# Expert weights stored by partition in the host arrays, w1 and w3 loaded together

### Which function is being tuned?

```python
D_MODEL, D_EXPERT, N_EXPERTS, TOP_K, MOE_BLOCK = 1024, 512, 32, 2, 128

def run(z):                      # one block: tokens, gates, expert
    tb, gb, eb = z
    xb = x_pad[tb]
    hb = jax.nn.silu(xb @ w1[eb]) * (xb @ w3[eb])
    return (hb @ w2[eb]) * gb[:, None]

yb = lax.map(run, (slot_tok.reshape(nblk, MOE_BLOCK), slot_gate.reshape(nblk, MOE_BLOCK), blk_exp))
y = jnp.zeros((T + 1, D), yb.dtype).at[slot_tok].add(yb.reshape(P, D))
```

### Which lines change?

The host writes the expert weights in the order in which partitions take them: an array of w1 and w3 together, in which each partition of an expert has one run of 32 KB, and an array of w2, in which it has one of 16 KB. Before, the runs were 2 KB (w1, w3) and 4 KB (w2). w1 and w3 of an expert come in one load of 4 MB into one tile. Their semaphore counts 16 per pass in place of 32. The products are the same and in the same order.

```diff
--- before.py
+++ after.py
@@ -2033,7 +2033,7 @@
         def sem(name):
             return c.enter_context(nc.semaphore(name))
 
-        w1, w3, w2 = sb("w1", [P, 2, KT, FFN]), sb("w3", [P, 2, KT, FFN]), sb("w2", [P, 2, FFN // P, D])
+        w13, w2 = sb("w1_w3", [P, 2, KT, 2, FFN]), sb("w2", [P, 2, FFN // P, D])
         table = sb("slot_table", [P, MAX_BLOCKS + 2, 3], I32)
         tk, gt = sb("slots_to_gather", [P, 2, 3], I32), sb("slots_to_scatter", [P, 2, 3], I32)
         xg = sb("gathered", [P, 2, D])
@@ -2067,15 +2067,13 @@
                 for u in range(2):
 
                     sp.wait_ge(h_mm, 2 * i + u + 1)
-                    sp.dma_start(w1[:, u, :, :].rearrange("p k (o n) -> p o k n", o=1),
-                                 io["moe_w1"][:, ds(e[u], 1), :, :]).then_inc(w13_in[u], 16)
-                    sp.dma_start(w3[:, u, :, :].rearrange("p k (o n) -> p o k n", o=1),
-                                 io["moe_w3"][:, ds(e[u], 1), :, :]).then_inc(w13_in[u], 16)
+                    sp.dma_start(w13[:, u, :, :, :].rearrange("p k s (o n) -> p o (k s n)", o=1),
+                                 io["moe_w13"][:, ds(e[u], 1), :]).then_inc(w13_in[u], 16)
                 for u in range(2):
 
                     sp.wait_ge(y_mm, 4 * i + 2 * u + 2)
-                    sp.dma_start(w2[:, u, :, :].rearrange("p k (o n) -> p o k n", o=1),
-                                 io["moe_w2"][:, ds(e[u], 1), :, :]).then_inc(w2_in[u], 16)
+                    sp.dma_start(w2[:, u, :, :].rearrange("p k (o n) -> p o (k n)", o=1),
+                                 io["moe_w2"][:, ds(e[u], 1), :]).then_inc(w2_in[u], 16)
 
         @block.gpsimd
         def _(pool):
@@ -2132,13 +2130,13 @@
 
             def hidden(i, u):
                 pe.wait_ge(xT_c, 2 + 4 * i + 2 * u + 2)
-                pe.wait_ge(w13_in[u], 32 * i + 32)
+                pe.wait_ge(w13_in[u], 16 * i + 16)
 
                 pe.wait_ge(hid, 1 + 2 * i)
-                for z, w in enumerate((w1, w3)):
+                for z in range(2):
                     for n in range(FFN // P):
                         for k in range(KT):
-                            mm = nc.tensor.matmul(pH[:, u, z, P * n:P * n + P], w[:, u, k, P * n:P * n + P],
+                            mm = nc.tensor.matmul(pH[:, u, z, P * n:P * n + P], w13[:, u, k, z, P * n:P * n + P],
                                                   xT[:, u, k, :], start=k == 0, stop=k == KT - 1)
                 mm.then_inc(h_mm, 1)
 
@@ -2429,8 +2427,11 @@
     io["cache_mem_kT"] = give("cache_mem_kT", a["cache_mem_k"][0].transpose(0, 2, 1)).rearrange(
         "b (k p) m -> b p k m", p=P)
     io["cache_mem_v"] = give("cache_mem_v", a["cache_mem_v"][0]).rearrange("b (m p) n -> b p m n", p=P)
-    for n in ("w1", "w3", "w2"):
-        io["moe_" + n] = give("moe_" + n, a["moe_" + n][0]).rearrange("e (k p) n -> p e k n", p=P)
+    by_partition = lambda w: w.reshape(EXPERTS, -1, P, w.shape[-1]).transpose(0, 2, 1, 3)
+    w13 = np.stack([by_partition(a["moe_w1"][0]), by_partition(a["moe_w3"][0])], 3)
+    io["moe_w13"] = give("moe_w13", w13.reshape(EXPERTS, P, KT * 2 * FFN)).rearrange("e p x -> p e x")
+    io["moe_w2"] = give("moe_w2_", by_partition(a["moe_w2"][0]).reshape(EXPERTS, P, FFN // P * D)).rearrange(
+        "e p x -> p e x")
     io["h1"] = nc.dram_tensor("h1_rows", (T, D), F32, kind="Internal").ap()
     io["h2"] = nc.dram_tensor("h2_rows_and_zero", (T + 1, D), F32, kind="Internal").ap()
     io["y_rows"] = nc.dram_tensor("y_rows", (2 * T + SLOTS + 2 * P, D), F32, kind="Internal").ap()
```

### Where does the old version spend its time?

One profiled execution on the slowest core, in us unless ns is written; L12 is line 12 of the kernel. 1 busy time (PEld: TensorE's weight loads), 2 busy tenths in 40 slices (PEclk: granted clock), 3 DMA queues, 4 the chain that ended last, 5 costly groups with the idle time before them and its releaser, 6 DMA issues. The chain is left out here.

```text
span 3123.9 us, 45858 instructions
## 1 busy us (share of the span) xinstructions
PE 2384.4 (76%) x18856; PEld 1765.1 (57%) x18856; DVE 867.0 (28%) x1671; ACT 536.7 (17%) x1206; POOL 378.4 (12%) x468
## 2 busy tenths in 40 slices
PE   6688786888266666676877989878369999999940
PEld 4456463444255656563333767758158888888830
DVE  0321321000477777763120111210301111111125
ACT  0432431000133222320000121211000111001100
POOL 4000000000011112100230010110211100111025
PEclk9898788988588788897988999995579999999975
DMA  3210201111210000000624100013188999898934
GB/s 110 63 35 27 62 15 43 57 50 44 60 26 14 14 14 14 14 4 31 230 78 175 68 21 20 27 50 106 8 297 327 337 343 329 325 337 333 338 137 175
DMA packets 195633, 371.45 MB, mean 119 GB/s; under 512 B 23985, under 2 KB 83249, under 8 KB 194114
## 3 DMA queue, kind: packets, MB, share of 16 engines
q1 hardware_dynamic: 183394, 327.77, 29.4%
q0 software_dynamic: 12128, 42.03, 4.0%
HBM read 322.35 MB, written 47.43 MB: 118 GB/s over the span
## 5 line engine op out<-in xcount | busy, mean ns | idle before, releaser
L2141 PEld LDWEIGHTS pH<-gathered_T,w 128*128 128x128 f32 x4096 | 462.6, 193 | 9.3 <-issue 9.3
L2141 PE MATMUL pH<-gathered_T,w 128*128 128x128 f32 x4096 | 462.8, 276 | 1.7 <-DMA w<-in_moe_w 1.7
L557 PE MATMUL ps_proj<-xT,w_block 128*128 128x512 f32 (+1 forms) x672 | 236.4, 516 | 48.2 <-DMA w_block<-in_w_in 48.2
L2151 PE MATMUL pY<-w,hidden_T 128*128 128x512 f32 x512 | 230.3, 592 | 0.0
L557 PEld LDWEIGHTS ps_proj<-xT,w_block 128*128 128x128 f32 x672 | 117.3, 201 | 167.5 <-issue 167.5
L1149 PE MATMUL ps_rwkv<-x_transposed,y_level 64*64 64x64 f32 x1376 | 78.8, 278 | 133.1 <-DVE y_level L868 133.0
L383 PE MATMUL psT<-xT,w_head 128*128 128x384 f32 x384 | 134.6, 515 | 30.0 <-DMA w_head<-in_w_in 28.4
L2197 DVE TENSOR_TENSOR sigmoid<-sigmoid,pH 128x512 f32<-128x512 f32 x32 | 22.0, 688 | 479.6 <-ACT sigmoid L2185 479.6
L739 POOL TENSOR_TENSOR level_n<-grams,level_masks 128x256 f32<-128x256 f32 x104 | 87.8, 865 | 499.3 <-DVE grams L876 412.0
L1149 PEld LDWEIGHTS ps_rwkv<-x_transposed,y_level 64*64 64x64 f32 x1376 | 69.8, 188 | 136.9 <-issue 100.5
L2151 PEld LDWEIGHTS pY<-w,hidden_T 128*128 128x128 f32 x512 | 92.3, 190 | 91.8 <-issue 91.8
(11 more groups left out here) (396 smaller groups left out, 3451.6 us busy)
## 6 DMA issues: line engine op xcount, KB each, us to landing
w<-in_moe_w SPq DMA_DIRECT2D x96, 2048.0 KB, 12.5
expert_rows<-y_rows SPq DMA_DIRECT2D x9, 1024.0 KB, 9.2
mixT<-in_cache_mem_kT SPq DMA_DIRECT2D x8, 1024.0 KB, 11.1
cache_mem_v<-in_cache_mem_v SPq DMA_DIRECT2D x8, 1024.0 KB, 5.3
pa_rows<-pa_row SPq DMA_DIRECT2D x14, 580.5 KB, 2.9
pa_tile<-pa_rows SPq DMA_DIRECT2D x8, 903.0 KB, 6.3
w_block<-in_w_in POOLq DMA_DIRECT2D x14, 512.0 KB, 6.2
w_head<-in_w_in SPq DMA_DIRECT2D x12, 512.0 KB, 6.2
```

Of the source, the lines that this page charges most:

```text
L557: mm = nc.tensor.matmul(ps[:, 3 * b + q, 0:n], w[:, b, k, :], xT[:, k, c0:c0 + n], start=k == 0, stop=k == KT - 1)
L2141: mm = nc.tensor.matmul(pH[:, u, z, P * n:P * n + P], w[:, u, k, P * n:P * n + P], xT[:, u, k, :], start=k == 0, stop=k == KT - 1)
L2151: mm = nc.tensor.matmul(pY[:, z, :], hT[:, u, k, :], w2[:, u, k, HALF * z:HALF * z + HALF], start=k == 0, stop=k == 3)
```

### How fast was the old version?

| what | value |
|---|---|
| median of 3 runs | 3127.5 us |
| profiled execution | 3125.57 us, span 3123.9 us |
| PE (TensorE) busy | 2384.4 us, 76% of the span |
| DVE / ACT / POOL busy | 28% / 17% / 12% |
| packets of the SyncE queue | 183394, 327.77 MB |
| weight loads of the experts | 96 of 2048.0 KB, median 12.5 us from issue to landing |

### What did the forecast say?

TensorE was taken to bound the expert stage, so only the start of the first pass could move. Half of up to 15 us for slower gathers, about +7 us, gave 3134.5 us, range 3124 to 3147.

### What happened to the run time?

Run time stayed within half a per cent, up by 0.37%.

| | before | after |
|---|---|---|
| median of 14 runs each | 3123.89 us (3120.68 to 3131.33) | 3136.15 us (3130.5 to 3139.8) |
| ratio, 95% interval | 1 | 1.0037 [1.0029, 1.0045] |
| span of the profiled run | 3123.9 us | 3134.3 us |
| packets of the SyncE queue | 183394 | 109154 |

The account below looks back on a forecast made before the run.

Parts of the forecast that it names:

- Nothing to gain from faster loads: Later passes of the expert stage: weights are asked for well ahead and dense transfers already ran at 420 GB/s; little to win.
- The turns: First pass: each DMA engine alternates 16 gathered rows with 32 KB pieces, 22.5 us; up to 15 us more before first product.
- half weight: First pass: unsure whether whole runs or finer pieces take turns, it took half of up to 15 us, about +7 us.
- that case: First pass, whole 32 KB runs taking turns with gathered rows: up to 15 us more before the first product, 3142 us.
- Later passes: Later gathers have over 10 us to spare and scatters meet runs of 16 KB only; nothing added for them.
- The other side: First pass: runs cut up inside DMA engines, first weights land earlier, 1.7 us wait goes: 3126; no separate chance given.
- the 1.7 us wait for weights: First pass: the hidden products' only wait for weights; if only the weights came sooner it would go, giving 3126 us.

### Why was the prediction right in its mechanism and short in its size?

**The cause.** In the first pass of the expert stage, the gathers of the rows share the DMA engines with 12 MB of weights. After the change these engines sent about one packet of weights for each gathered row (240 for the 256 rows of the first two gathers; 48 and 48 in 4 us of the trace), and the change made those packets 32 KB instead of 2 KB: 1.213 us of an engine in place of 0.084. TensorE needs both gathered tiles before its first product, so that product started 12.74 us later. Nearly all of it stayed in the total. 1.25 us came back in the first 256 products (30.37 us in place of 31.62), and from there to the last scatter both kernels take 678.23 us, with TensorE busy for 676.60 of them, so nothing could make up the rest: 3123.89 us became 3136.15, or 1.0037 [1.0029, 1.0045] times as long. With the new layout kept and only the pieces cut back to 2 KB the kernel took 3122.33 us (0.9998 [0.9981, 1.0016] of before); with pieces of 32 KB but 8 MB of the first loads issued only after the gathers had landed it took 3121.08 us (0.9993 [0.9979, 1.0008]).

The Trainium skill, page "DMA: Bandwidth & Descriptors", section "Queues, rings and completion order", says that each DMA engine takes turns between its queues packet by packet, with some 9 to 17 descriptors typical of a packet. On the turns the trace agrees: the rows of the two gathers and 240 long pieces of weights went out about one for one. On the size the measurement decides: one row went out for one piece of 16 or 32 KB, and with the 2 KB pieces of the kernel before one row for about two (464 for 256 rows).

**Nothing to gain from faster loads.** The prediction held that TensorE bounds the later passes and that longer runs cannot shorten them. Right: over 658 us of later passes TensorE was busy throughout, and behind the first 256 products the stage took the same 678.23 us as before. The transfers were slightly more efficient, a DMA share of 0.82 for the same 322 GB/s instead of 0.87, and nothing waited for that. The prediction also held that little speed was left, from 420 GB/s in a dense stretch; between 2288 and 2304 us the changed kernel moved a mean of 432 GB/s. The same page of the Trainium skill, section "Bandwidth", gives 435.2 GB/s as the ceiling of the SBUF side, and the measured 432 lies just below it.

**The turns.** The prediction estimated that each engine takes turns between 16 rows and 16 long pieces, 1.41 us each time and 22.5 us in all, with the last row landing 32.0 us after the load of the slot table, which opens the stage, was issued (2310 less 2277.98). Measured: the transposes that waited for it started at 31.39. The single terms fit, 1.25 and 0.16 us against 1.213 and 0.159. That the sum fits as well is luck, for two errors in it offset each other. The rows took 18.5 us and not 22.5, 1.16 us each: the 32 KB packets ended near 2305 us, with w1 and w3, and the last rows alternated with 16 KB packets of w2. And the first row started 11.88 us after the slot table's load was issued, where the prediction had them from 9.0 on (2287 less 2277.98).

**The term that was mis-sized: half weight.** The prediction doubted whether whole runs or finer parts take turns, and put half of the 15 us, +7, into the time. The traces show whole runs. What was forecast for that case, 3142, was above the 3136.15 measured, for three reasons. The base was lower (3123.89 us as median of 14 runs instead of 3127.5 of 3). The landing of the second gather moved by 14.7 us, but the first product by 12.7, as before the change it had waited 1.72 us for weights after the rows were there; the prediction saw that wait and did not subtract it. And 1.25 us came back in the first 256 products. So the term was mis-sized by its weight: 7 us forecast, 11.6 us by the ratio. That 3134.5 us came within 2 us of 3136.15 is luck: the base was 3.6 us too high, and the term was 5.3 us too low against the 12.3 us between the medians.

**Later passes.** That later gathers and scatters would not be felt, with over 10 us to spare, was right for the time, but much of that room was used up. The scatters rose from a median of 7.5 us to 9.4. Of the two gathers in a pass, the second took between 13.4 and 16.5 us (4.9 in the last pass) in place of between 5.1 and 7.9. From the landing of a later gather to the transposes that read it, the least time left was 12.8 us before the change and 4.9 after it. TensorE waited for none of them.

**The other side.** The strongest rival that the prediction named, runs cut up inside the engines so that the 1.7 us wait for weights goes and 3126 is reached, did not happen. That wait did go, but because the rows had become the later of the two.

### What carries over to other kernels?

Longer runs made the loads slightly cheaper (a DMA share of 0.82 in place of 0.87 at 322 GB/s) and their packets longer, and a small gather on another queue, which TensorE was waiting for, paid for a packet ahead of each of its rows: before lengthening runs, look for what shares the engines and what waits for it. In the later passes slack hid this (4.9 us of it were left); the first pass, where everything is asked for at once, had none. Cutting the pieces, or issuing only the first load ahead of the gather and the rest behind it, took the cost away without giving up the layout (0.9998 and 0.9993 of the time before). Neither was measurably faster than the kernel before.

### What did the runs show of the hardware that was not expected?

- The turns are one for one only with long pieces. While the 256 rows of the first two gathers went out, 505 pieces of 2 KB started, but 277 of 8 KB and 261 of 16 KB. So from 2 KB to 8 KB the second gather went only from 8.3 to 10.7 us, and the first product moved by only 0.7 us, as with 2 KB it had been waiting 1.59 us for weights; from 8 KB to 16 KB it moved by 5.3 us. Why about two pieces of 2 KB go out for each row is open; nothing between 2 and 8 KB was tried.
- SyncE's issue depends on the number of pieces. With w1 and w3 in 2 KB and w2 in 4 KB pieces, the two loads of w2 occupied its queue for 19.91 us in the first pass; with w2 in one 16 KB piece for each partition they took 0.94 us (w1 and w3 in 16 KB) and 0.92 us (in 32 KB).
- The first 256 hidden products took 31.62 us in the kernel before, 30.37 in the one after and 29.04 to 31.22 in the experiments. In the first 10 us of them the granted clock was 0.71 before and 0.83 after, and 0.50 ahead of them in both. In the experiments it was 0.75, 0.88, 0.95 and 0.98 where the products took 31.22, 29.93, 29.22 and 29.04 us: the sooner the clock rose, the shorter they were. What decides when it rises was not tried.
